# A two-block model on one core: head 0 of the delta rule and its decay among the gate projection's products

## The chip, the core and the metric

The kernel runs on one core of one Trainium2 chip. A core has a matrix engine (PE, whose weight loads are a row of their own, PEld), a vector engine (DVE), a scalar engine (ACT) that applies functions from a table, a general engine (POOL) and a queue engine (SP) that starts transfers. Each works through its own queue in order, and they meet through semaphores only. The metric is the device time of one execution in microseconds (us); lower is better.

## What is computed

Two blocks of a transformer-like model in float32, sequence 512, width 1024, and then a third block with four branches. The change lies in the second block's mixer, a gated delta rule with 8 heads of width 128:

```python
proj = h @ w_in                                  # 1024 -> 4096 + 16
qkv, z, b, a = jnp.split(proj, ...)              # 3072, 1024, 8, 8
qkv = jax.nn.silu(causal_conv(qkv, conv_w))      # 4 taps
beta = jax.nn.sigmoid(b)
g = -jnp.exp(a_log) * jax.nn.softplus(a + dt_bias)
# per head, in chunks:
gc = jnp.cumsum(g); decay = exp(gc_i - gc_j), lower triangle
a_mat = strict(k_beta @ k.T * decay)
sol = triangular_solve(a_mat + I, [v * beta, k_beta * exp(gc)])
# scan over chunks: v_new = u - w @ state; o = q_dec @ state + attn @ v_new; state update
o = rms_norm(o, out_norm) * silu(z)
y = o @ w_out
```

The kernel takes chunks of 128 positions, four per head, and solves the triangular system with an inverse that doubles its block size six times.

## The kernel before, in words

**Projection.** `gdn_in_pe` forms `gin`, 32 groups of 128 output rows (m = 0 to 31, two to a piece of weights n). A product of float32 is made from three products of high and low parts: `whi` is ACT's rounded copy of the weights (`act_ahead`), `wlo` DVE's remainder (`dve_ahead`), `gxhi` and `gxlo` the input. A group is 8 steps of three matmuls of 512 columns, 24 in all. Groups 0 to 23 are q, k and v; ACT copies each to `gpad`, DVE convolves into `gtmp`, ACT writes its silu to `qkv`. Groups 24 to 31 are the gate z; ACT writes its silu to `gz`. Weights pass through three buffers (`stage`, load0 to load2), so a piece's load starts when the piece three places ahead in `stream()` has been used. The buffers hold modulation weights ("ada") too, which DVE sums itself (`dve_ada`, eight operations) and PE reduces.

**Decay.** After group 31 comes `gba`, 24 matmuls for b and a. Then a chain over all engines: ACT copies (`ba`), PE transposes (`bat`), DVE and ACT form softplus and g, PE sums them (`gsum`), DVE and ACT form exponentials.

**Heads.** A head has 28 stages, 0 to 27. Stage 0: ACT squares q and k. Stage 1: PE totals them (`gq`, `gk`: 2 matmuls of 512 columns, recorded as 4) and spreads the decay (`bg`, `bb`); ACT takes ln and exp for both norms, POOL scales q and k (`kn`), DVE forms `kb` and the exponent `dt`, ACT two exponentials, the second of which frees the PSUM bank of `bg`. Stage 2: 8 products and 8 transposes into four banks (b1 to b4), then DVE and POOL form the matrix. Stage 3: POOL's first level, PE's transpose, with two filler matmuls (`pe_busy`) ahead of it for heads 0 and 4. Stages 4 to 15: the inverse, six levels, in turn 4 products (8 records) and 8 products (16 records, 8 in stage 15), with a copy by ACT and two additions by DVE between. Stage 16: 8 products. Stages 17 to 23: the recurrence, chunk after chunk. Stages 24 to 27: norm, transpose, gate.

**Order.** `gdn_rounds` lists rounds. Round r holds stage r - begin of every head under way, each engine goes round by round, and begin is 0, 2, 4, 6, 17, 19, 21, 23, which gives 51 rounds. Heads h and h + 4 share a lane of four tiles. DVE sums the modulation pieces 12 to 23 at the ends of the rounds. From round `TAIL` = 40 the output projection's first products go between. PSUM banks are handed out in turn by `take`: 7 of them in rotation, and the taker waits for whoever reads the bank's last content.

## Time and profile before

| what | us |
|---|---|
| median of 3 runs (lowest, highest) | 2980.37 (2973.99, 2980.59) |
| the profiled execution's own time | 2972.05 |
| its span | 2970.7 |
| gate products, first to last (m = 24 to 31) | about 831.5 to 875 |
| `gba` and the decay's chain | about 875 to 887.4 |
| rounds of the delta rule, until the last head's transpose | 887.4 to 1168.4 |

A timeline row begins with the start, then the length of a merged run of instructions, engine, line, operation, output <- inputs, the count (a float32 product of 128 columns is two records), and in brackets the idle time before it and who ended that. A row of the table of stretches has the stretch, its length, then busy time and count of PE, PEld, DVE, ACT and POOL, the granted clock of PE (1.00 is 2.4 GHz, 0.50 is 1.2 GHz), the transfers' share and GB/s.

### The profile page before, as it was taken

The page shows a single profiled execution, that of the slowest core. Times are in us where ns is not written, and L with a number is a line of the kernel's source. Part 1 is how long each engine was busy: PE and PEld are TensorE (multiplying, and loading weights), DVE is VectorE, ACT ScalarE, POOL GpSimd, SP SyncE. Part 2 cuts the span into 40 slices and gives each one's busy share as a digit, 9 for nine tenths or more (in the row PEclk, how much of TensorE's full clock was granted, in tenths as well). Part 3 has the DMA queues.
Part 4 walks back from the last instruction along what each step waited for, and adds up shares of the span by engine and source line. Part 5 has one row for each costly group of instructions (what it writes and reads, how often), then busy time and mean ns, then how long its engine had stood idle before and what let it go on. Part 6 is the DMA issues. An engine that isn't in the chain of part 4 may idle for free. (4 is left out here: it accounts for less than half of the span.)

```text
span 2970.7 us, 35911 instructions
## 1 busy us (share of the span) xinstructions
PE 2799.7 (94%) x14515; PEld 2295.3 (77%) x14515; DVE 1705.3 (57%) x2729; ACT 1236.6 (42%) x2032; POOL 248.5 (8%) x225
## 2 busy tenths in 40 slices
PE   7999999999998989899999998999999998999998
PEld 5777788787877888688877775788788766788886
DVE  6786553537846775443578886433425387644344
ACT  3665321224333344233477775422233355432222
POOL 0000000000005441100000000122100003100000
PEclk9999999999999999899999999999999999999999
DMA  5243253422231110344599993211231214322321
GB/s 231 87 147 114 107 194 126 181 74 85 114 121 57 58 43 29 110 172 161 190 332 351 354 369 137 85 47 61 100 104 46 85 40 152 128 86 78 114 82 68
DMA packets 72092, 387.61 MB, mean 130 GB/s; under 512 B 8234, under 2 KB 9934, under 8 KB 36174
## 3 DMA queue, kind: packets, MB, share of 16 engines
q1 hardware_dynamic: 58512, 349.20, 32.4%
q10 hardware_dynamic: 10382, 26.07, 2.5%
q0 software_dynamic: 3024, 9.98, 1.0%
q8 instruction: 115, 1.88, 0.3%
q14 instruction: 59, 0.48, 0.1%
HBM read 368.43 MB, written 22.03 MB: 131 GB/s over the span
## 5 line engine op out<-in xcount | busy, mean ns | idle before, releaser
L340 DVE TENSOR_TENSOR wlo<-stage,whi 128x1024 fp32r<-128x1024 f32 (+3 forms) x504 | 532.0, 1095 | 332.4 <-ACT whi L352 330.1
L352 ACT ACTIVATE whi<-stage 128x1024 fp32r<-128x1024 f32 (+3 forms) x504 | 440.7, 922 | 229.6 <-PE ps L642 202.7
L642 PE MATMUL ps<-whi,mxhi 128*128 128x512 f32 (+1 forms) x528 | 204.5, 387 | 10.8 <-DVE wlo L340 8.7
L642 PE MATMUL ps<-bxhi,whi 128*128 128x512 f32 x480 | 199.9, 416 | 11.1 <-DVE y0lo L340 4.0
L642 PE MATMUL ps<-whi,mxlo 128*128 128x512 f32 (+1 forms) x528 | 197.9, 375 | 0.0
L642 PE MATMUL ps<-wlo,mxhi 128*128 128x512 f32 (+1 forms) x528 | 197.9, 375 | 0.0
L642 PE MATMUL ps<-bxhi,wlo 128*128 128x512 f32 x480 | 189.6, 395 | 0.0
L642 PE MATMUL ps<-bxlo,whi 128*128 128x512 f32 x480 | 189.1, 394 | 0.0
L340 DVE TENSOR_TENSOR wlo<-more,whi 128x1024 fp32r<-128x1024 f32 (+1 forms) x126 | 142.2, 1171 | 44.6 <-ACT whi L352 43.7
L348 DVE SCALAR_TENSOR_TENSOR part<-stage,small,part 128x256 f32<-128x256 f32 x259 | 151.2, 584 | 9.2
L642 PE MATMUL ps<-gwide 128*128 128x128 f32 x1088 | 134.7, 283 | 13.9 <-POOL gwide L340 10.9
L642 PE MATMUL ps<-lxhi,whi 128*128 128x512 f32 x352 | 140.6, 399 | 2.7 <-DVE lxlo L348 1.6
L642 PEld LDWEIGHTS ps<-gwide 128*128 128x128 f32 x1088 | 129.2, 198 | 16.7 <-POOL gwide L340 13.5
L642 PE MATMUL ps<-fxhi,whi 128*128 128x512 f32 x352 | 138.6, 394 | 2.4 <-DVE fxlo L348 1.2
L352 ACT ACTIVATE whi<-more 128x1024 fp32r<-128x1024 f32 (+1 forms) x126 | 121.1, 1011 | 40.5 <-PE ps L642 36.0
L642 PE MATMUL ps<-fxhi,wlo 128*128 128x512 f32 x352 | 137.2, 390 | 0.0
L642 PE MATMUL ps<-lxhi,wlo 128*128 128x512 f32 x352 | 137.2, 390 | 0.0
L642 PE MATMUL ps<-fxlo,whi 128*128 128x512 f32 x352 | 137.2, 390 | 0.0
L642 PE MATMUL ps<-lxlo,whi 128*128 128x512 f32 x352 | 137.2, 390 | 0.0
L642 PEld LDWEIGHTS ps<-whi,mxhi 128*128 128x128 f32 x528 | 100.0, 189 | 39.7 <-DVE wlo L340 16.5
L642 PEld LDWEIGHTS ps<-bxhi,whi 128*128 128x128 f32 x480 | 91.4, 190 | 31.6 <-issue 9.1
L642 PEld LDWEIGHTS ps<-whi,mxlo 128*128 128x128 f32 x528 | 100.1, 190 | 18.2
(602 smaller groups left out, 6233.5 us busy)
## 6 DMA issues: line engine op xcount, KB each, us to landing
stage<-in_gu SPq DMA_DIRECT2D x92, 1024.0 KB, 5.1
stage<-in_ada SPq DMA_DIRECT2D x40, 1024.0 KB, 4.9
more<-in_gu SPq DMA_DIRECT2D x40, 1024.0 KB, 6.8
stage<-in_dn SPq DMA_DIRECT2D x26, 768.0 KB, 4.4
stage<-in_dn SPq DMA_DIRECT2D x19, 1024.0 KB, 6.6
stage<-in_gin SPq DMA_DIRECT2D x16, 1024.0 KB, 4.9
stage<-in_gt SPq DMA_DIRECT2D x16, 1024.0 KB, 5.0
more<-in_dn SPq DMA_DIRECT2D x13, 1024.0 KB, 6.3
```

The costliest lines, as they stand in the source:

```text
L340: return e.do.tensor_tensor(out, x, y, op)
L348: return e.do.scalar_tensor_tensor(out, x, c, y, op0, op1)
L352: return e.do.activation(out, x, f, **kw)
L642: return self.p.do.matmul(out, lhsT, rhs, start=start, stop=stop, skip_group_check=True)
```

## The change

`gba` moves ahead of the gate's products. The gate's 64 steps (`feed` takes so many) are dealt out: 4, the transposes, 8, the sums, 4, and then 3 behind each of head 0's stages 0 to 15, which all engines now run there. Head 0 has a lane of its own in the tiles of `gtmp` (`gmore`), in the gate part five banks rotate (0 to 4) while the gate's groups have 5 and 6, the gate's silu on ACT stands at stages given by a table, and `begin` becomes -16, 0, 2, 4, 6, 17, 19, 21: 49 rounds, heads 0 and 4 now in different phases of the same stretch. The stages' bodies move unchanged into `gdn_pe_stage`, `gdn_act_stage`, `gdn_dve_stage` and `gdn_pool_stage`.

```diff
+        if n == 11:
+            w("gba", [0])
...
+        L.lane = [more[0:4], wide[4:8], wide[8:12], wide[12:16]]
+        L.ak, L.at = [more[4]] + low[5:8] + low[0:4], [more[5]] + low[13:16] + low[8:12]
+        L.state = [more[6]] + wide[0:3]
...
-        for k, _ in enumerate(self.pe_gemm("gin", "gin", range(16), L.X, self.normed("n3"), lead=2, busy=3)):
+        for k, _ in enumerate(self.pe_gemm("gin", "gin", range(12), L.GX, self.normed("n3"), lead=2, busy=3)):
...
+        self.banks(range(5))
+        gate = self.pe_gemm("gin", "gin", range(12, 16), L.GX, self.normed("n3"), at=(5, 6))
...
+        feed(4)
         ps, vacant = self.take("bat")
...
+        feed(8)
         ps, vacant = self.take("gsum")
...
+        feed(4)
+        for st in range(16):
+            self.gdn_pe_stage(L, 0, st)
+            feed(3)
+            if st == 10:
+                self.pe_ada(1, 11)
...
+        self.act_ahead("gin", 13, False)
+        fin(23)
         self.pin("natural_log_exp_and_others")
...
+        gate(24, ACT.Copy)
         a.wait_ge(V("ksc"))
         act(a, L.sm(4), L.sm(4), ACT.Exp).then_inc(*A.up("ksc"))
         act(a, L.small[:, 5:7, :], L.small[:, 2:4, :], ACT.Exp).then_inc(*A.up("dec"))
+        gate(25, ACT.Copy)
+        for st in range(16):
+            self.gdn_act_stage(L, 0, st)
+            if st == 0:
+                self.act_ahead("gin", 14, False)
+            if st == 1:
+                self.pin("silu_and_others")
+                for m in (0, 1):
+                    a.wait_ge(A(("gz", m)))
+                    act(a, L.sz[:, m, :], L.sz[:, m, :], ACT.Silu).then_inc(*A.up(("gz", m)))
+            if st in self.GATES:
+                gate(self.GATES[st], ACT.Silu)
+            if st == 5:
+                self.act_ahead("gin", 15, False)
...
+        for st in range(16):
+            self.gdn_dve_stage(L, 0, st)
+            if st == 1:
+                self.dve_ahead("gin", 14, False)
+            if st == 4:
+                for _ in self.dve_ada(1, 11):
+                    pass
+            if st == 6:
+                self.dve_ahead("gin", 15, False)
+            if st == 12:
+                self.dve_mod(1, 2)
...
+        for st in range(16):
+            self.gdn_pool_stage(L, 0, st)
...
-    SPLIT, TAIL, STAGES = 36, 40, 28
+    SPLIT, TAIL, STAGES = 34, 38, 28
+    GATES = {2: 26, 5: 27, 8: 28, 10: 29, 13: 30, 15: 31}
...
-        begin = []
-        for h in range(8):
-            begin.append(max(begin[h - 1] + 2 if h else 0, begin[h - 4] + 17 if h >= 4 else 0))
+        begin = [-16, 0]
+        for h in range(2, 8):
+            begin.append(max(begin[h - 1] + 2, begin[h - 4] + 17 if h >= 4 else 0))
```

PE before, head 0's stages 1 and 2 (`gwide` and `glow` are its lane, `ps0` to `ps6` the banks): nothing stands between them, and of b1 to b4 the last goes to the bank of `gq`, `ps0`.

```order
L642 MATMUL ps0<-gwide_7222,small_49 128x512 [waits s_pool,s_vector,s_scalar,s_matmuls]
L642 MATMUL ps1<-gwide_7222,small_49 128x512 [waits s_scalar]
L642 MATMUL ps2<-small_49,gwide_7222 128x128 x4
L642 MATMUL ps3<-small_49,glow_7223 128x128 [waits s_vector]
L642 MATMUL ps3<-small_49,glow_7223 128x128 x3
L642 MATMUL ps4<-gwide_7222,qkv_5746 128x128 [waits s_scalar,s_vector]
L642 MATMUL ps4<-gwide_7222,qkv_5746 128x128 x3
L642 MATMUL ps5<-qkv_5746 128x128 [waits s_pool]
L642 MATMUL ps5<-qkv_5746 128x128 x3
L645 MATMUL ps6<-small_49,qkv_5746 128x128 x4
L645 MATMUL ps0<-small_49,qkv_5746 128x128 x4
```

PE now, the same two stages (`gmore` is head 0's lane), the last matmuls of the nine between them and stage 2.

```order
L643 MATMUL ps2<-gmore_5753,small_49 128x512 [waits s_scalar]
L643 MATMUL ps3<-gmore_5753,small_49 128x512 [waits s_scalar]
L643 MATMUL ps4<-small_49,gmore_5753 128x128 x4
L643 MATMUL ps0<-small_49,gmore_5753 128x128 [waits s_vector]
...
L643 MATMUL ps5<-gxlo_5745,whi_55 128x512
L643 MATMUL ps5<-gxhi_5744,wlo_56 128x512
L643 MATMUL ps1<-gmore_5753,qkv_5746 128x128 [waits s_scalar,s_vector]
L643 MATMUL ps1<-gmore_5753,qkv_5746 128x128 x3
L643 MATMUL ps2<-qkv_5746 128x128 [waits s_pool]
...
L646 MATMUL ps3<-small_49,qkv_5746 128x128 x4
L646 MATMUL ps4<-small_49,qkv_5746 128x128 x4
```

Nine gate matmuls came in between, and b4 now goes to `ps4`, the bank of `bg`. `take` is called for all four banks before stage 2's first product, so that product waits for `bg`'s reader. Behind the gate's last product the rounds begin, with head 1 in the place that head 0 had (lane `gwide`), and b4 is again in `ps4`:

```order
L643 MATMUL ps1<-qkv_5746,gmore_5753 128x128 x4
L643 MATMUL ps2<-gwide_5751,small_49 128x512 [waits s_scalar]
L643 MATMUL ps3<-gwide_5751,small_49 128x512 [waits s_scalar]
L643 MATMUL ps4<-small_49,gwide_5751 128x128 x4
...
L643 MATMUL ps6<-qkv_5746,gmore_5753 128x128
L643 MATMUL ps0<-qkv_5746,gmore_5753 128x128
L643 MATMUL ps1<-gwide_5751,qkv_5746 128x128 [waits s_scalar,s_vector]
...
L646 MATMUL ps4<-small_49,qkv_5746 128x128 x4
```

Head 0's stages 16 and 17 (the rows with `qkv,gmore`) now stand ahead of and behind head 1's stage 1. On ACT, before, the last gate silu, `gba`'s copy and the first stage stood in one row; now the copies and splits of the weights stand among them:

```order
L353 ACTIVATE gz_5747<-ps6 128x512 [waits s_matmuls]
L353 ACTIVATE gmore_5753<-gsmall_5750 128x512
L353 ACTIVATE gmore_5753<-qkv_5746 128x512 x2
L353 ACTIVATE whi_55<-stage_50 128x1024 [waits s_load1]
L353 ACTIVATE whi_55<-stage_50 128x1024
L353 ACTIVATE gmore_5753<-ps2,small_49 128x512 [waits s_matmuls]
L353 ACTIVATE gmore_5753<-gmore_5753,small_49 128x512 [waits s_scalar]
L353 ACTIVATE gmore_5753<-ps3,small_49 128x512 [waits s_matmuls]
```

The two `whi` rows moved between head 0's stage 0 (squares) and its stage 1 (the four rows of ln and exp begin after them).

## Rows read from the trace of the kernel before

**Rows 1.** The page's first part: busy time, share, instructions of each engine.
```profile
PE 2799.7 (94%) x14515; PEld 2295.3 (77%) x14515; DVE 1705.3 (57%) x2729; ACT 1236.6 (42%) x2032; POOL 248.5 (8%) x225
```

**Rows 2.** Table of stretches from the decay's chain to the last head's transpose.
```profile
881.00:887.40 6.40, 1.05 (x8) 0.84 (x8) 3.67 (x16) 2.87 (x10) 0.00 (x0) 0.87 0.00 0
887.40:894.80 7.40, 6.28 (x21) 4.05 (x21) 1.65 (x4) 3.14 (x5) 2.54 (x2) 0.65 0.00 0
894.80:944.00 49.20, 38.38 (x253) 32.03 (x254) 31.48 (x57) 23.42 (x40) 24.62 (x21) 0.93 0.12 44
944.00:988.20 44.20, 41.93 (x371) 41.23 (x369) 39.32 (x51) 8.96 (x15) 24.73 (x22) 1.00 0.20 72
988.20:1048.50 60.30, 51.83 (x399) 46.26 (x400) 39.86 (x78) 28.69 (x61) 25.80 (x22) 1.00 0.15 53
1048.50:1067.50 19.00, 17.29 (x136) 15.65 (x135) 13.13 (x28) 10.71 (x28) 9.29 (x8) 1.00 0.16 56
1067.50:1124.00 56.50, 50.85 (x422) 50.27 (x420) 44.60 (x64) 18.97 (x58) 24.74 (x22) 0.94 0.11 39
1124.00:1168.40 44.40, 40.05 (x323) 38.01 (x322) 23.84 (x49) 24.35 (x81) 7.46 (x7) 1.00 0.13 48
```

**Rows 3.** Timeline of PE: decay's sums, head 0's stages 1, 2 and 3.
```profile
884.28 0.63 PE L642 MATMUL ps<-gsmall,small 128*128 128x32 f32 x4 [2.25 <-DVE gsmall L344]
887.44 3.75 PE L642 MATMUL ps<-gwide,small 128*128 128x512 f32 x4 [2.53 <-ACT gwide L352]
...
894.77 1.16 PE L642 MATMUL ps<-gwide,qkv 128*128 128x128 f32 x8 [1.08 <-DVE gwide L340]
...
897.53 1.88 PE L642 MATMUL ps<-small 128*128 128x512 f32 x4
901.62 0.66 PE L645 MATMUL ps<-small,gwide 128*128 128x128 f32 x4 [2.21 <-POOL gwide L340]
```

**Rows 4.** Timeline of ACT and DVE for head 0's stages 0 and 1.
```profile
886.15 0.63 ACT L352 ACTIVATE gwide<-gsmall 128x512 f32<-128x512 f32 x1 [0.34 <-DVE gsmall L340]
...
896.33 0.58 ACT L352 ACTIVATE gwide<-ps 128x512 f32<-128x512 f32 x1
...
894.03 0.69 DVE L340 TENSOR_TENSOR gwide<-qkv,ps 128x512 f32<-128x512 f32 x1 [5.71 <-POOL qkv L340]
```

**Rows 5.** The same stages of head 2, at full clock: PE, then ACT.
```profile
917.31 1.88 PE L642 MATMUL ps<-gwide,small 128*128 128x512 f32 x4
...
923.61 3.51 PE L642 MATMUL ps<-gwide 128*128 128x128 f32 x16 [2.29 <-POOL gwide L340]
926.95 1.06 PE L642 MATMUL ps<-gwide,qkv 128*128 128x128 f32 x8
927.85 1.06 PE L642 MATMUL ps<-qkv 128*128 128x128 f32 x8
...
918.37 0.69 ACT L352 ACTIVATE gwide<-ps,small 128x512 f32<-128x512 f32 x1 [0.27 <-PE ps L642]
...
924.79 0.58 ACT L352 ACTIVATE gwide<-ps 128x512 f32<-128x512 f32 x1
```

**Rows 6.** Projection products on PE, fourteen apart, and a split of weights on ACT.
```profile
877.38 0.39 PE L642 MATMUL ps<-gxhi,whi 128*128 128x512 f32 x1
...
880.55 0.39 PE L642 MATMUL ps<-gxhi,wlo 128*128 128x512 f32 x1
...
842.88 2.00 ACT L352 ACTIVATE whi<-stage 128x1024 fp32r<-128x1024 f32 x2
```

**Rows 7.** PE where a projection's product follows small products.
```profile
1153.44 0.48 PE L642 MATMUL ps<-gyhi,whi 128*128 128x512 f32 x1
1153.75 0.40 PE L642 MATMUL ps<-gylo,whi 128*128 128x512 f32 x1
```

**Rows 8.** DVE on one modulation piece, and the landing of `in_gin` transfers.
```profile
846.63 3.61 DVE L348 SCALAR_TENSOR_TENSOR part<-stage,small,part 128x256 f32<-128x256 f32 x7
...
DMA to landing us min/median/max: 4.7/4.9/10.4
```

More of the change, by code:

```diff
@@ L1557, in gdn @@
         self.banks(range(7))
+        wide, low = self.at("gwide", [P, 16, 512], 46), self.at("glow", [P, 16, 512], 20)
+        more = self.at("gmore", [P, 9, 512], 94)
+        wide, low, more = ([t[:, i, :] for i in range(t.shape[1])] for t in (wide, low, more))
+        L.lane = [more[0:4], wide[4:8], wide[8:12], wide[12:16]]
+        L.ak, L.at = [more[4]] + low[5:8] + low[0:4], [more[5]] + low[13:16] + low[8:12]
+        L.state = [more[6]] + wide[0:3]
+        L.GX = L.X
+        L.X = tuple(self.at(n, [P, 8, 512], o, F32R) for n, o in (("gyhi", 62), ("gylo", 70)))
+        self.wrg, self.shifted, self.wrs = self.spare[:, 0:64], self.spare[:, 64:128], self.spare[:, 128:136]
+        self.count = self.at("count", [P, P], 101.25)[:, :]
+        L.rounds = self.gdn_rounds()
         self.gdn_in_pe(L)
@@ L1561, in gdn @@
         self.gdn_in_pool(L)
-        self.fence = [s.now() for s in (self.P, self.A, self.V, self.G)]
-        wide, low = self.at("gwide", [P, 16, 512], 46), self.at("glow", [P, 16, 512], 20)
-        more = self.at("gmore", [P, 9, 512], 94)
-        slots = [t[:, i, :] for t in (wide, low, more) for i in range(t.shape[1])]
-        slots = slots[0:40]
-        L.lane = [slots[4 * i:4 * i + 4] for i in range(4)]
-        L.ak, L.at = slots[20:24] + slots[16:20], slots[28:32] + slots[24:28]
-        L.state = slots[32:36]
-        L.X = tuple(self.at(n, [P, 8, 512], o, F32R) for n, o in (("gyhi", 62), ("gylo", 70)))
-        self.wrg, self.shifted, self.wrs = self.spare[:, 0:64], self.spare[:, 64:128], self.spare[:, 128:136]
-        self.count = self.at("count", [P, P], 101.25)[:, :]
-        self.banks(range(7))
-        L.rounds = self.gdn_rounds()
         self.gdn_pe(L)
@@ L1590, in gdn_in_pe, with feed @@
         self.pe_total("xs3", self.sq, self.V(("f0", "t", 6)), more=self.last_square, busy=2)
-        for k, _ in enumerate(self.pe_gemm("gin", "gin", range(16), L.X, self.normed("n3"), lead=2, busy=3)):
-            if k in (95, 143, 191, 239):
+        for k, _ in enumerate(self.pe_gemm("gin", "gin", range(12), L.GX, self.normed("n3"), lead=2, busy=3)):
+            if k in (95, 143, 191):
                 self.pe_ada(1, 6 + k // 48 + (k > 94))
-        for _ in self.pe_gemm("gba", "gba", [0], L.X, self.normed("n3")):
+        for _ in self.pe_gemm("gba", "gba", [0], L.GX, self.normed("n3")):
             pass
+        self.banks(range(5))
+        gate = self.pe_gemm("gin", "gin", range(12, 16), L.GX, self.normed("n3"), at=(5, 6))
+        def feed(count):
+            for _ in range(count):
+                next(gate)
+        feed(4)
         ps, vacant = self.take("bat")
@@ L1615, in fin @@
             act(a, L.qkv[:, m, :], L.tmp[m % 6], ACT.Silu).then_inc(*A.up(("fin", m)))
-        for n in range(16):
+        for n in range(12):
             self.act_ahead("gin", max(n, 1))
@@ L1620, in gdn_in_act @@
                 use = ("gin", m)
-                if m == 24:
-                    fin(23)
                 a.wait_ge(P_(use))
-                if m >= 24:
-                    act(a, L.sz[:, m - 24, :], self.bank(use)[:, :], ACT.Silu).then_inc(*A.up(free(use), ("gz", m - 24)))
-                    continue
                 if m >= 3:
@@ L1633, in gdn_in_act @@
                     fin(m - 1)
+        self.act_ahead("gba", 0)
+        a.wait_ge(P_(("gba", 0)), A(("fin", 18)))
+        act(a, L.tmp[0][0:16, :], self.bank(("gba", 0))[0:16, :], ACT.Copy).then_inc(*A.up(free(("gba", 0)), "ba"))
+        self.act_ahead("gin", 13, False)
+        fin(23)
         self.pin("natural_log_exp_and_others")
-        self.act_ahead("gba", 0)
-        a.wait_ge(P_(("gba", 0)))
-        act(a, L.tmp[0][0:16, :], self.bank(("gba", 0))[0:16, :], ACT.Copy).then_inc(*A.up(free(("gba", 0)), "ba"))
         a.wait_ge(V("softplus"))
@@ L1643, in gdn_in_act, with gate @@
         act(a, L.s3(0), L.ba[:, :, 0:8], ACT.Exp, scale=-1.0).then_inc(*A.up("beta"))
+        def gate(m, f):
+            use = ("gin", m)
+            a.wait_ge(P_(use))
+            act(a, L.sz[:, m - 24, :], self.bank(use)[:, :], f).then_inc(*A.up(free(use), ("gz", m - 24)))
+        gate(24, ACT.Copy)
         a.wait_ge(V("ksc"))
@@ L1730, in gdn_pe @@
         done = self.gdn_ada(L)
-        tri, ident, ones = self.c("tri"), self.c("ident"), self.c("ones")
-        p.wait_ge(*self.fence)
+        self.banks(range(7))
         for r, live in enumerate(L.rounds):
@@ L1985, in gdn_pool, with gdn_pool_stage @@
+    def gdn_pool(self, L):
+        g, G, V, A, P_ = self.g, self.G, self.V, self.A, self.P
+        g.wait_ge(P_(("gin", 31)))
+        for live in L.rounds:
+            for h, st in live:
+                self.gdn_pool_stage(L, h, st)
+    def gdn_pool_stage(self, L, h, st):
         g, G, V, A, P_ = self.g, self.G, self.V, self.A, self.P
```

490 lines of the change are left out of this document (250 added, 240 removed).

## The prediction

> **What bounds the kernel now.** I read the page's first part, then a table of stretches over the delta rule, then the timelines of PE, ACT and DVE where the heads begin. The first part [rows 1] shows PE busy for 94% of the span, so a change pays only by what PE waits, or by what it runs at the lower clock. The stretches [rows 2] give both. From 881.0 to 1168.4, 287.4 us, PE is busy for 247.7 and idle for 39.8. The idle time is 5.4 + 1.1 us in the decay's chain and head 0's first stages, 10.8 while heads 1 to 3 join (894.8 to 944.0), 2.3 with four heads in their inverses, 8.5 while heads 4 to 6 join, 1.7 in the two rounds to head 7's stage 2, and 5.7 + 4.4 behind. The granted clock is 0.65 in the 7.4 us from 887.4, which means mostly 1.2 GHz: the four records of stage 1's totals take 3.75 us there and 1.88 for head 2 [rows 3, 5]. PE has the same products in both kernels; the sum below is one of waits and of clock, told in stretches.
>
> **Gate part, after.** Its 64 steps take 43.5 us in either kernel (14 matmuls are 3.17 us apart, so 0.2264 each [rows 6], times 192) and drop out. Between them now come:
> - Head 0's stages 1 to 15. Stage 1 is two totals, 1.7, and 16 records; eight records take 0.90 [rows 5], so 3.5. Stage 2 is 2.7 (894.77 to 897.53 [rows 3]). Stage 3's transposes 0.4, and 136 records for stages 4 to 15, 15.2. Together 21.8 us.
> - Head 0's two filler matmuls, 1.9 us [rows 3]. Before, they ran in time in which PE waited for POOL anyway (2.2 us more behind them). Now they stand among products and cost their full length.
> - The decay's transposes and sums, 1.05 us of PE [rows 2], no longer with waits of 2.3 and 2.5 us around them [rows 3]. I cost these waits at nothing: 4, 8 and 4 steps, 2.7, 5.4 and 2.7 us, cover them, while the chain's links are of 1 to 3 us even with ACT's splits of the weights (2.0 [rows 6]) between.
> - Switching. A projection's product behind small ones begins the next 0.31 us later instead of 0.23 [rows 7]: 17 returns to the gate's products at 0.1 are 1.7, bounds 0.8 and 4.
> - One wait that isn't covered, ahead of stage 2. Count from `gba`'s end. PE comes to stage 1 at 14.4 (16 steps, transposes, sums, three steps) and through it and three more steps to 20.0. ACT does head 0's copy and squares from 12.9 until 14.5, and then, behind them in its queue, the two splits of piece 14, until 16.5. Only then ln and exp. For head 2, from the first ln to the end of the exponential that frees the bank of `bg` is 924.79 + 0.58 - 918.37 = 7.0 us [rows 5]. Stage 2's first product waits for this end now, since its fourth bank is that of `bg`; before, head 0 waited only for `kb`, which was ready about 2.2 us sooner (894.03 + 0.69 against 896.33 + 0.58 [rows 4]). So PE starts at 23.5 and waits 3.5 us, bounds 2.5 and 4.5.
> - The pairs of stages of the inverse have no such wait. Each has 2.1 us of gate products behind it, and needs ACT's copy (0.6) or one addition by DVE (0.7 [rows 4]) and POOL's product, which starts ahead. DVE's piece 11 (4.0 us [rows 8] with its first operation) lies behind stage 2, where DVE has nothing for 9 us.
>
> Sum: 21.8 + 1.9 + 1.0 + 1.7 + 3.5 = 29.9 us.
>
> **From the gate's last product to the next head's stage 2.** Before: from the last `gba` product (880.55 + 0.39 [rows 6]) to 894.77, 13.8 us. After, from gate 31's end: head 0's stage 16 runs at once (1.8), ACT copies it (until 2.5), then head 1's copy and squares, and the first total can start 1.3 us after that copy starts (887.44 - 886.15 [rows 3, 4]), at 3.8. The first ln follows 1.06 later (917.31 to 918.37 [rows 5]), and 7.0 on, at 11.9, the bank of `bg` is free. So 11.9, of which PE waits 2.0 and 3.9. Together the two places give 29.9 + 11.9 - 13.8 = **+28.0**.
>
> **Heads 2, 3 and 4 join** as 1, 2 and 3 did, in 49.2 us [rows 2]. Head 2's stage 2 waits for the bank of `bg` as well now, +0.9. Head 0's recurrence and last transpose come in here, 30 records, 3.3 us of PE, in a stretch with 10.8 us idle; I take half of it as hidden, bounds none and all: +1.6. Head 4's fillers stood in a wait before and stand in full rounds now: +1.0, bounds 0 and 1.9. Together **+3.5**.
>
> **The end.** Up to head 7's stage 2 the rounds are alike. Behind it everything of one head is missing compared with before, since the two rounds from 1048.5 to 1067.5 fall away and heads 5 to 7, not 4 to 7, are in the inverse. A head is 3.5 + 2.7 + 0.4 + 15.2 + 1.8 (stage 16) + 2.9 (26 records of the recurrence) + 0.4 = 26.9 us of PE, and the join's wait of 1.7 goes with it. With three heads instead of four between a head's product and its next one, waits of the other engines show more; I take +1.3, bounds 0 and 6. Together **-27.3**.
>
> **Clock.** The waits of 3.5 and 3.9 us are longer than the two of 2.2 to 2.3 us behind which the totals of head 1 and the 16 records at 923.61 ran slow: 3.51 us, where eight take 0.90 [rows 5], so 1.7 too much. I take one such fall behind each of the two, 1.5 each, **+3.0**, bounds 0 and 5. That the slow start at 887.4 is gone is in the 11.9 already.
>
> Trace against page: the Trainium skill, page "TensorE: Matmul & The Clock Gate", section "HAM oscillation — how this bites in real kernels", says that the penalty of re-warming is paid anew at each idle gap that is long enough. By that rule closing the gap at 881 should pay twice, for the wait and for the clock. The row agrees that the clock fell there, and the answer turns on whether the two new waits count as such gaps.
>
> **Sum:** 28.0 + 3.5 - 27.3 + 3.0 = +7.2 us, on the profiled execution's 2972.05 (span 2970.7). That execution was 8.3 us under the median of the runs, so I put the difference on the median: 2980.4 + 7.2 = 2987.6.
>
> **Rivals.**
> *The tail keeps its length (slower).* In the 56.5 us from 1067.5 DVE is busy 44.6 and PE 50.9, eight rounds [rows 2]: 5.6 and 6.4 us a round. One head's inverse less takes 1.3 us a round from PE and 0.7 from DVE: 5.1 against 4.9. If the rounds are then led by DVE's queue, with the modulation pieces at each round's end and the additions behind them, a round takes some 5.8, and 0.7 times eight, 5.6 us, of the saving is lost. It decides once DVE's chain exceeds 5.1 us a round. For it: PE waited for DVE in this stretch already. Against: with four heads from 944.0 DVE is 89% busy and PE waits 2.3 us only. Sum: 7.2 + 5.6 - 1.3 = +11.5, 2991.9.
> *Piece 15 lands late (slower).* Its buffer comes free when DVE has done piece 11, about 6 us behind stage 2's end. Landing takes 4.9 us, 10.4 at most [rows 8]; ACT reaches its split at about 12. At 10.4 ACT stands 4.4 us with head 0's copies queued behind it, PE some 3: +10, 2990.5. It decides from a landing of 7 us or so.
> *The waits close (faster).* If ACT's and POOL's queues run ahead so that the two waits are of 1 us each, the clock then stays (-3.0), head 0's recurrence is hidden whole and the fillers too: 7.2 - 2.5 - 2.9 - 3.0 - 1.6 - 1.0 = -3.8. To be faster by over 0.3% the joining heads, with 10.8 us of waits, would have to give 5 us as well, say 2971. The granted clock of 0.93 in the join [rows 2] would then be 1.00. This is the way in which the rule of the Trainium skill named above would work for the change. Against it: those waits are POOL's for one head's matrix (2.2 us [rows 3]), a chain that the change doesn't touch.
> *It doesn't do what it says.* That head 0's chain isn't hidden would show as waits between the stages in the gate part; at 1 us for each of 12 it is +12. I see no link longer than its cover, and count it to the slower cases.
>
> **Chances.** 0.3% is 8.9 us, about what a measurement of this kernel can tell from no change. The forecast, with its own range from 2978 to 2991, has 0.55. The tail has 0.2, late weights or uncovered stages 0.12, closing waits 0.13, of which most ends within 0.3%. Of the forecast's own range a part lies over 2989.3. Faster by over 0.3%: 0.08. Within: 0.57. Slower: 0.35. The low ends of all bounds give 26.1 + 0.9 - 28.6 + 0 = -1.6, the high ends 31.3 + 6.1 - 22.6 + 5.0 = +19.8, which they won't all reach at once. The range that should hold the time 8 times in 10 is 2974 to 2998, on the low side as far as the closing waits and the spread of the runs ask.
>
> **What would show it.** Steps in the profile of the changed kernel: the stretch from `gba`'s end to gate 31's end is 43.5 + 29.9 = 73.4 us; PE waits 3.5 us ahead of the first `gmore,qkv` products, ended by ACT's exponential of a PSUM bank, and 3.9 us ahead of head 1's; no other wait over 0.5 us in the gate part; from there to head 1's stage 2 11.9; to head 4's stage 2 about 52.7; from head 7's stage 2 to its last transpose 100.9 + 19.0 - 27.3 = 92.6. The forecast is wrong if a stage of the inverse waits on ACT, which stands behind a gate's silu or a piece not landed; if the granted clock stays at 1.00 through both waits; or if the last 92.6 us are nearer to 97.

## The result

| kernel | median, us | lowest to highest | ratio to before, 95% interval |
|---|---|---|---|
| before | 2979.06 | 2973.99 to 2983.97 (19 runs) | |
| after | 2985.49 | 2977.46 to 2993.62 (19 runs) | 1.0022 (1.0014 to 1.0030) |

The change makes the kernel slower by 6.4 us of median. The interval of the ratio gives 4.2 to 8.9 us, which doesn't hold zero and lies within 0.3%. 7.2 us had been forecast.

The two profiled executions are further apart than that, 2970.7 and 2988.4 us of span. The part of the program ahead of the gate's projection is the same code in both, and the first product of `gin` begins at 699.1 before and at 705.7 after: 6.6 us of the 17.7 lie there and say nothing about the change. From that product to head 7's last transpose (1168.4 and 1188.0) it is 469.3 and 482.3 us, +13.0, and behind it 1.9 less. The profiled execution of the kernel before was also 7.0 us below its own median (2972.05 and 2979.06). So the profiles tell where time goes; how much it is has to come from the medians.

The table of stretches of the kernel after, cut at the same events as [rows 2]: `gba`'s end, head 0's stage 2, the end of gate 31, head 1's stage 2, those of heads 4, 5 and 7, and the last transpose. The columns are those of [rows 2].

```profile
843.40:866.90 23.50, 20.09 (x96) 15.40 (x94) 9.44 (x24) 13.63 (x25) 2.54 (x2) 0.99 0.11 43
866.90:918.90 52.00, 51.49 (x299) 44.47 (x300) 18.18 (x26) 11.75 (x18) 12.34 (x11) 0.97 0.21 81
918.90:931.20 12.30, 6.20 (x42) 4.89 (x40) 5.72 (x14) 8.03 (x14) 2.49 (x2) 1.00 0.00 0
931.20:986.00 54.80, 43.58 (x270) 37.87 (x271) 29.48 (x56) 24.21 (x49) 24.64 (x21) 0.84 0.13 43
986.00:1053.70 67.70, 64.15 (x544) 61.36 (x543) 56.77 (x82) 21.03 (x41) 31.84 (x28) 1.00 0.16 60
1053.70:1095.20 41.50, 34.49 (x229) 30.68 (x230) 24.04 (x52) 18.77 (x42) 18.80 (x16) 0.88 0.15 52
1095.20:1188.00 92.80, 82.26 (x645) 79.25 (x644) 63.14 (x107) 39.23 (x130) 26.78 (x24) 0.94 0.16 58
```

| stretch | forecast, us | measured, us |
|---|---|---|
| `gba`'s end to the end of gate 31 | 73.4, and 1.5 for the clock | 75.5 |
| to head 1's stage 2 | 11.9 | 12.3 |
| heads 2, 3 and 4 join | 52.7, and 1.5 for the clock | 54.8 |
| head 4's stage 2 to head 7's | 104.5 (as before) | 109.2 |
| head 7's stage 2 to the last transpose | 92.6 | 92.8 |

Four of the five lie within 0.6 us. The one that had been taken as unchanged is 4.7 us longer. The places of the waits show in PE's timeline of the kernel after (start, length, instruction, and in brackets the idle time ahead and who ended it), the first at head 0's stage 2, then head 1's stages 1 to 3, then head 5's stages 2 and 3 and, at 1065.00, head 6's stage 1.

```profile
866.89 2.05 PE L643 MATMUL ps<-gmore,qkv 128*128 128x128 f32 x8 [3.40 <-ACT gmore L353]
868.72 1.64 PE L643 MATMUL ps<-qkv 128*128 128x128 f32 x8
...
922.68 1.99 PE L643 MATMUL ps<-gwide,small 128*128 128x512 f32 x4 [1.85 <-ACT gwide L353]
...
931.16 1.84 PE L643 MATMUL ps<-gwide,qkv 128*128 128x128 f32 x8 [4.26 <-ACT qkv L353]
932.79 1.91 PE L643 MATMUL ps<-qkv 128*128 128x128 f32 x8
...
939.70 1.09 PE L646 MATMUL ps<-small,gwide 128*128 128x128 f32 x4 [3.79 <-POOL gwide L341]
...
1053.71 1.13 PE L643 MATMUL ps<-gwide,qkv 128*128 128x128 f32 x8 [1.71 <-ACT gwide L353]
...
1064.30 0.91 PE L646 MATMUL ps<-small,gwide 128*128 128x128 f32 x4 [3.27 <-POOL gwide L341]
1065.00 3.34 PE L643 MATMUL ps<-gwide,small 128*128 128x512 f32 x4
```

Head 0's stage 2 waits 3.40 us where 3.5 was forecast; head 1's stages 1 and 2 wait 1.85 and 4.26 where 2.0 and 3.9 was. From 866.9 to 918.9 PE is busy for 51.49 of 52.00 us: the thirteen stages of head 0 that follow among the gate's products make PE wait 0.5 us between them. Eight records behind each of the two long waits take 2.05 and 1.84 us, behind the wait of 1.71 they take 1.13. The totals at 1065.00 take 3.34 us, at 1.2 GHz for most of it, where those of [rows 5] take 1.88.

The name in brackets is a guess of the profile. At head 1's stage 2 it is another ACT instruction (`qkv`), but PE starts 0.26 us behind the end of the exponential that reads `bg`'s bank there (930.32 + 0.58), as at head 0 (866.05 + 0.58, then 866.89).

ACT's timeline around the first wait, and where piece 15 arrives:

```profile
856.15 0.63 ACT L353 ACTIVATE gmore<-gsmall 128x512 f32<-128x512 f32 x1
856.67 1.15 ACT L353 ACTIVATE gmore<-qkv 128x512 f32<-128x512 f32 x2
857.71 1.99 ACT L353 ACTIVATE whi<-stage 128x1024 fp32r<-128x1024 f32 x2
859.60 0.68 ACT L353 ACTIVATE gmore<-ps,small 128x512 f32<-128x512 f32 x1
...
865.51 0.63 ACT L353 ACTIVATE gmore<-gmore 128x512 f32<-128x512 f32 x1 [3.24 <-DVE gmore L349]
866.05 0.58 ACT L353 ACTIVATE gmore<-ps 128x512 f32<-128x512 f32 x1
...
885.46 2.01 ACT L353 ACTIVATE whi<-stage 128x1024 fp32r<-128x1024 f32 x2 [1.53 <-DMA stage<-in_gin]
887.37 0.58 ACT L353 ACTIVATE gmore<-ps 128x512 f32<-128x512 f32 x1
```

The two splits of piece 14 stand between the squares and the first ln, and the exponential that reads `bg`'s bank from PSUM (866.05) is the last thing before PE starts, both as the prediction has it. From the ln's start (859.60) to that exponential's end it is 7.03 us, 7.0 had been taken. Piece 15 makes ACT wait 1.53 us, and the copy behind its split holds PE for 0.40 us only, at 888.00. So the rival of late weights doesn't decide here.

### The profile page after: what moved, and what is told of

It is laid out like the page before. It is cut to its first block and busy times, and to the rows that moved or that the text cites. A ratio compares the mean times of both kernels' runs of the same rounds, so it can differ in the third digit from the quotient of the medians.

```text
span 2988.4 us, 35917 instructions
## 1 busy us (share of the span) xinstructions
PE 2815.2 (94%) x14515; PEld 2307.4 (77%) x14515; DVE 1701.9 (57%) x2729; ACT 1240.2 (41%) x2036; POOL 249.4 (8%) x225
## 3 DMA queue, kind: packets, MB, share of 16 engines
q8 instruction: 115, 1.88, 0.3%
## 5 line engine op out<-in xcount | busy, mean ns | idle before, releaser
L643 PE MATMUL ps<-gwide 128*128 128x128 f32 x816 | 107.0, 291 | 9.9 <-POOL gwide L341 7.0
L643 PEld LDWEIGHTS ps<-wlo,mxhi 128*128 128x128 f32 x528 | 100.2, 190 | 15.7
```

Of the source, the lines that this page charges most:

```text
L643: return self.p.do.matmul(out, lhsT, rhs, start=start, stop=stop, skip_group_check=True)
```

## The experiments

Theory A: what makes the change slower are waits that have moved rather than gone. Stage 2 takes four PSUM banks with one wait, so it starts when the slowest reader of the four is done; and with these waits the clock falls. Rival B: head 0 among the gate's products is dear in itself (fillers, switching, ACT's splits). Rival C: moving the decay costs time. Rival D: the last rounds, with three heads in their inverses, are led by DVE and give the head back.

Each kernel was timed against the kernel before on its chip, medians of this one and of that given as "this against that".

### Fillers for heads 1 and 5 instead of 0 and 4

```diff
-            self.pe_busy(b, {0: 2, 4: 2}.get(h, 0))
+            self.pe_busy(b, {1: 2, 5: 2}.get(h, 0))
```

> The changed kernel with the two filler matmuls ahead of stage 3's transposes given to heads 1 and 5 instead of 0 and 4. Theory: the fillers now stand where PE waits for POOL (head 1's and 5's stage 3) and no longer among products. Head 0's 1.9 us in the gate part go, head 4's cost up to 1.9 us goes, and head 1's and head 5's waits of 3.8 and 3.3 us shrink to 1.9 and 1.4 without moving what follows; fewer falls of the clock in the joining rounds, 1 to 3 us more. Against the kernel before: +6.4 - 1.9 - 1.0 - 2 = +1.5 us, ratio 1.0005. Rival: the fillers do not touch the clock, only their own length counts: +3.5 us, ratio 1.0012. Rival: they cost nothing at either place: +6.4 us, ratio 1.0021.

Measured: 2981.73 against 2978.77, ratio 1.0011 (1.0001 to 1.0022). PE's timeline at head 0's stage 3:

```profile
870.36 0.67 PE L646 MATMUL ps<-small,gmore 128*128 128x128 f32 x4 [1.80 <-POOL gmore L341]
```

Without the fillers PE waits for POOL for as long as they took (two of [rows 3]'s kind, 1.9 us). Three steps of the gate's products, 2.0 us, don't cover POOL's first level. So the fillers in the gate part cost nothing, and the prediction's 1.9 us is right as a length and wrong as a cause. The ratio is lower than after's by 0.0011, with intervals that overlap, and its interval holds the theory's 1.0005 and both rivals, 1.0012 and 1.0021: what the fillers are worth at heads 1 and 5 isn't decided.

### A wait for each bank where it is first written

```diff
-            p.wait_ge(V(("kb", h)), *v1, *v2, *v3, *v4)
+            p.wait_ge(V(("kb", h)), *v1)
...
-            p.wait_ge(G(("qn", h)))
+            p.wait_ge(G(("qn", h)), *v2)
...
+            p.wait_ge(*v3)
...
+            p.wait_ge(*v4)
```

> The changed kernel in which stage 2 waits for each of its four PSUM banks only where it first writes it, not for all four ahead of its first product. Theory: both new waits of PE contain 2.2 us for the bank of bg. The wait in the gate part becomes 3.4 - 2.2 = 1.2 us, that at head 1's stage 2 becomes 4.3 - 2.2 = 2.1 us, and the end of stage 2 comes as much sooner, since the fourth bank is written 2.2 us behind the first. Against the kernel before: +6.4 - 4.4 = +2 us, ratio 1.0007, less a fall of the clock or two. Rival: the bank was free anyway and the wait is that for kb: no change, waits of 3.4 and 4.3 us, ratio 1.0021.

Measured: 2970.23 against 2978.77, ratio 0.9970 (0.9961 to 0.9980): 8.5 us faster than before, with an edit of four lines. PE's timeline at stage 2 of heads 0 and 1:

```profile
864.66 1.16 PE L643 MATMUL ps<-gmore,qkv 128*128 128x128 f32 x8 [1.01 <-DVE gmore L341]
865.65 1.06 PE L643 MATMUL ps<-qkv 128*128 128x128 f32 x8
...
924.83 1.16 PE L643 MATMUL ps<-gwide,qkv 128*128 128x128 f32 x8 [1.87 <-DVE gwide L341]
```

Both waits are shorter by 2.39 us, they now end with DVE's `kb`, which is the data, and the records behind them run at 2.4 GHz: 1.16 and 1.06 us where after has 2.05 and 1.64, and 1.16 at head 1 where it has 1.84. With head 1's second eight (1.91 in after, 1.06 here) that is 4.8 us of waiting and 3.0 of clock. From after's +6.4 to this kernel's -8.5 it is 14.9, so nearly half lies elsewhere. The profile shows where: 103.1 us from head 4's stage 2 to head 7's, where after's two profiles have 109.2 and 106.5, and 50.0 in the joins for 54.8 and 53.2. One place of the first kind is shown further down, in the kernel before. I had expected a gain at these two waits only, and a kernel that stays 2 us slower than before.

### ACT's split of piece 14 behind head 0's stage 1

```diff
-            if st == 0:
+            if st == 1:
                 self.act_ahead("gin", 14, False)
-            if st == 1:
```

> The changed kernel in which ACT splits piece 14 of the gate's weights behind head 0's stage 1 instead of ahead of it. Theory: ln and exp start 2.0 us sooner (less where PE's totals come last: the first total can't start before 14.4 us behind the last gba product, so the first ln at 15.5 instead of 16.5), PE's wait ahead of head 0's stage 2 becomes 3.4 - 1.0 = 2.4 us. Piece 14 is wanted some 15 us later, so nothing else moves. Against the kernel before: +5.4 us, ratio 1.0018. Rival: the queue of ACT had nothing to do with the wait: 3.4 us as before.

Measured: 2979.27 against 2978.77, ratio 1.0005 (0.9995 to 1.0016). PE's timeline at head 0's stage 2:

```profile
860.94 1.42 PE L643 MATMUL ps<-gmore,qkv 128*128 128x128 f32 x8 [2.58 <-ACT gmore L353]
862.15 1.91 PE L643 MATMUL ps<-qkv 128*128 128x128 f32 x8
```

The splits had taken 1.99 us of ACT ahead of the ln, and taking them away shortens PE's wait by 0.82. Behind a wait of 2.58 us the clock falls too: the first eight records take 1.42, the next 1.91. The wait is within 0.2 us of the 2.4 expected. The time is not: 1 us less than after had been expected, and the medians give 5.9 less (+0.5 for +6.4), with intervals that overlap a little. The profile too is shorter, above all in the joins and up to head 7's stage 2 (52.6 and 105.7 us for 54.9 and 109.2), which the edit doesn't touch, so what of it is chance stays open.

### All three edits

> The changed kernel with all three edits: fillers at heads 1 and 5, banks waited for one by one, piece 14's split behind stage 1. Theory: the gate part's wait is 3.4 - 2.2 - 1.0 = 0.2 us, head 1's 2.1 us, the gate part 43.5 + 21.8 + 1.0 + 3.5 (switching as measured) + 0.2 = 70 us instead of 75.4. Sum against the kernel before: +6.4 - 3.2 - 2.2 - 2.9 - 3 (clock) = -5 us, ratio 0.9983. Rival: what is gained comes back as waits of the joining heads, which are led by POOL and not by where they begin: between 0 and +3 us.

Measured: 2974.83 against 2978.77, ratio 0.9984 (0.9974 to 0.9994). By the medians that is 4.6 us worse than the bank edit alone; the two intervals share only 0.9974 to 0.9980. PE's timeline at head 0's stages 2 and 3, then DVE's:

```profile
858.37 1.16 PE L643 MATMUL ps<-gmore,qkv 128*128 128x128 f32 x8 [0.20 <-DVE gmore L341]
...
868.00 1.11 PE L646 MATMUL ps<-small,gmore 128*128 128x128 f32 x4 [4.65 <-POOL gmore L341]
```

```profile
861.48 3.46 DVE L341 TENSOR_TENSOR wlo<-stage,whi 128x1024 fp32r<-128x1024 f32 x2 [2.13 <-ACT whi L353]
864.86 1.27 DVE L341 TENSOR_TENSOR gmore<-ps,gmore 128x512 f32<-128x512 f32 x2
```

Stage 2 starts nearly at once. But DVE's remainder of piece 14 stands ahead of stage 2 in DVE's queue. It needs ACT's split, which now comes later; DVE waits 2.13 us, works 3.46 on the remainder, and only then forms head 0's matrix from the products that had been ready. POOL follows, and PE waits 4.65 us at stage 3, with no fillers there. One half of a split was moved and the other was not. With the split moved alone this cost nothing, since stage 2 came later and its products were not waiting. So the -5 us expected, against -3.9 measured, was met by luck: stage 2's wait is the 0.2 us of the theory, but the 4.65 us were in no term of it.

### Only the decay among the gate's products

The decay stays where the change puts it (4 steps, the transposes, 8, the sums, 4), then the other 48 steps follow in one piece; all heads run in the 51 rounds of the kernel before, with `begin`, `SPLIT` and `TAIL` as there, and head 0's stages leave the gate part on ACT, DVE and POOL too (not shown):

```diff
-        for st in range(16):
-            self.gdn_pe_stage(L, 0, st)
-            feed(3)
-            if st == 10:
-                self.pe_ada(1, 11)
+        feed(32)
+        self.pe_ada(1, 11)
+        feed(16)
...
-        begin = [-16, 0]
-        for h in range(2, 8):
-            begin.append(max(begin[h - 1] + 2, begin[h - 4] + 17 if h >= 4 else 0))
+        begin = []
+        for h in range(8):
+            begin.append(max(begin[h - 1] + 2 if h else 0, begin[h - 4] + 17 if h >= 4 else 0))
```

> One half of the change alone: the decay's projection and chain stand among the gate's products (4, 8, 4 steps), the other 48 steps run in one piece, and all eight heads run in the 51 rounds as in the kernel before (head 0 in the lane gmore, its fillers in stage 3 as before). Theory: between the last gate product and head 0's stage 2 now lie a silu and a table load (1.9 us), copy and squares (1.3), the totals to the first ln (1.1) and 4.8 us to kb, and no wait for a bank that matters: 9.1 us instead of 13.8, while 1.05 us of PE work moved ahead. -3.7 us against the kernel before, ratio 0.9988, -5 with a fall of the clock less. Rival: the two waits ahead of the totals are all that counts and the longer silu and table load eat them: 0 us.

Measured: 2975.46 against 2979.22, ratio 0.9988 (0.9979 to 0.9997). PE's timeline behind the gate's last product:

```profile
886.27 1.98 PE L643 MATMUL ps<-gmore,small 128*128 128x512 f32 x4 [3.15 <-ACT gmore L353]
...
892.36 1.16 PE L643 MATMUL ps<-gmore,qkv 128*128 128x128 f32 x8 [2.32 <-DVE gmore L341]
```

Rival C falls: this half of the change gains 3.8 us, since the waits of 2.3 and 2.5 us around the sums are gone [rows 3] and a single one of 3.15 stands ahead of stage 1. From the last projection product to stage 2 it is 9.2 us here (883.13 to 892.36) and 13.8 before, 9.1 had been expected. By subtraction of medians the other half, head 0's stages in the gate part with the new round order, loses the rest, 10.2 us between this kernel's -3.8 and the change's +6.4.

### The waits filled with products, at the change's own times

```diff
+            if h < 2:
+                p.wait_ge(*v1)
+                self.pe_busy(b1, 3)
             p.wait_ge(V(("kb", h)), *v1, *v2, *v3, *v4)
```

It adds six matmuls whose result is overwritten, inside the two long waits.

> The changed kernel with three filler matmuls (2.8 us at full clock) in the first bank of stage 2 for heads 0 and 1, inside PE's waits of 3.4 and 4.3 us; nothing else is changed and no wait goes. Theory of the clock: the low clock behind these two waits (heads' products of 1.16 us took 2.05 and 1.84) and in the rounds behind them is what the waits cost beyond their length; held busy, PE stays at full clock there, and the time falls by 2 to 5 us: against the kernel before +3 us, ratio 1.001. Rival: the falls come from the joining heads' own waits and are a matter of chance: +6.4 us as the changed kernel, ratio 1.0021.

Measured: 2982.04 against 2979.22, ratio 1.0007 (0.9998 to 1.0016). PE's timeline at stage 2 of heads 0 and 1, and the table's row of the joins:

```profile
867.02 1.13 PE L643 MATMUL ps<-gmore,qkv 128*128 128x128 f32 x8 [0.79 <-ACT gmore L353]
...
930.13 1.13 PE L643 MATMUL ps<-gwide,qkv 128*128 128x128 f32 x8 [0.74 <-ACT qkv L353]
```

```profile
930.10:981.80 51.70, 39.46 (x271) 34.69 (x272) 29.55 (x57) 24.05 (x49) 24.58 (x21) 0.93 0.12 42
```

The bank still ends both waits, and head 0's stage 2 starts 161.1 us behind the first product of `gin`, as in after; the lengths change: 1.13 for 2.05 and 1.84. The joins take 51.7 us at a granted clock of 0.93, after's two profiles have 54.8 at 0.84 and 53.2 at 0.91. The slowdown goes from 6.4 to 2.8 us, which puts the two falls of the clock at 3.6. The intervals of the two ratios overlap by 0.0002, so the size is rough (3.0 had been forecast).

### The bank edit in the kernel before

The same four lines, nothing of the change.

> The kernel before with the one edit that the changed kernel took well (stage 2 waits for each bank where it first writes it). Theory: before, head 0's fourth bank was that of gq and free in time, and of the others heads 2 and 3 (and 4 to 6 with their second or third bank) meet the bank of bg, where PE has other work up to 1 us: -1 to -3 us, ratio 0.9995. So the bank was a cost of the changed order above all. Rival: the edit helps any order alike: -9 to -15 us, ratio 0.996, and then it says nothing on the change.

Measured: 2974.62 against 2979.22, ratio 0.9984 (0.9975 to 0.9993). PE's timeline at stage 2 of heads 0 and 4:

```profile
894.18 1.16 PE L642 MATMUL ps<-gwide,qkv 128*128 128x128 f32 x8 [1.89 <-DVE gwide L340]
...
1009.63 1.06 PE L642 MATMUL ps<-gwide,qkv 128*128 128x128 f32 x8
1011.38 1.13 PE L642 MATMUL ps<-qkv 128*128 128x128 f32 x8 [0.70 <-issue]
```

and the same place, head 4's stage 2, in the kernel before (in the changed order head 5 stands there):

```profile
1010.87 1.13 PE L642 MATMUL ps<-gwide,qkv 128*128 128x128 f32 x8 [1.70 <-ACT gwide L352]
```

Head 0's wait still ends with the data, DVE's `kb`, as [rows 3] has it (1.89 us here, where stage 1 ran faster, 1.08 there). Head 4's of 1.70 us is a bank's, and falls to 0.70 behind the first products. So both kernels pay for the single wait, before 4.6 us and after 14.9; 1 to 3 had been expected for before. With the edit in both, the changed order is no longer the slower one: 0.9970 / 0.9984 = 0.9986. This is the test between theory A and rival B, and A stands as far as the loss goes: it hangs on how stage 2 waits for its banks. That the change then gains is not shown. The two intervals overlap, the kernels ran on two chips, and the changed kernel with the bank edit and two fillers moved, further down, has 0.9984 as well, the same as before with the edit.

### Banks, fillers for heads 1 and 5, and the gate's steps dealt by need

```diff
-            feed(3)
+            feed(6 if st in (1, 2) else 2 if st > 3 and st % 2 == 0 else 3)
...
-    GATES = {2: 26, 5: 27, 8: 28, 10: 29, 13: 30, 15: 31}
+    GATES = {2: 26, 3: 27, 6: 28, 9: 29, 13: 30, 15: 31}
```

with the bank edit and the fillers of the first experiment. Six steps stand behind stages 1 and 2, where ACT's and POOL's chains are longest, two behind stages with the shorter ones.

> The changed kernel with the banks waited for one by one, the gate's steps dealt out as 3, 6, 6, 3 and then 2 and 3 in turn behind stages 0 to 15, the gate's silus on ACT moved to where their groups then end, and the fillers at heads 1 and 5. Theory: real products take the place of head 0's fillers and of the last wait ahead of its stage 2: 1.9 + 1.0 us less in the gate part than with the banks alone, nothing else: -8.5 - 2.9 = -11 us against the kernel before, ratio 0.9962. Rival: two steps (1.4 us) do not cover ACT's copy or POOL's level and the inverse begins to wait, up to 0.5 us for each of six stages: -8 us, ratio 0.9972.

Measured: 2965.41 against 2979.22, ratio 0.9955 (0.9941 to 0.9968), 5 runs of it: 13.8 us faster than before and the best version here. Its table of stretches:

```profile
836.00:858.00 22.00, 22.00 (x105) 17.25 (x104) 7.94 (x23) 12.26 (x22) 2.55 (x2) 1.00 0.11 45
858.00:904.20 46.20, 45.73 (x287) 40.49 (x286) 20.28 (x28) 12.87 (x20) 12.33 (x11) 1.00 0.24 92
904.20:914.10 9.90, 6.18 (x42) 4.84 (x40) 3.52 (x8) 6.65 (x10) 2.49 (x2) 1.00 0.01 2
914.10:961.60 47.50, 37.88 (x274) 32.09 (x275) 31.70 (x63) 25.24 (x52) 24.59 (x21) 1.00 0.13 45
961.60:1065.20 103.60, 95.38 (x772) 88.62 (x771) 79.94 (x131) 39.80 (x83) 50.52 (x44) 0.99 0.17 62
1065.20:1157.70 92.50, 81.98 (x646) 78.95 (x644) 63.82 (x109) 39.19 (x130) 26.77 (x24) 0.94 0.16 58
```

From `gba`'s end to head 0's stage 2 PE is busy throughout. The gate part and the stretch to head 1's stage 2 take 78.1 us where after's take 87.8, and the joins 47.5 at a clock of 1.00 where after's take 54.8 at 0.84. The last stretch is 92.5 us, and 92.5 to 93.6 in every kernel with the 49 rounds.

### The same without any fillers

```diff
-            self.pe_busy(b, {1: 2, 5: 2}.get(h, 0))
+            self.pe_busy(b, 0)
```

> The kernel with banks one by one and the gate's steps dealt out 3, 6, 6, 3, 2, 3 ..., but with no filler matmuls at any head's stage 3. Nothing waits for a filler: all it can do is keep PE's clock up while it waits for POOL at heads 1 and 5. Theory that fillers hold the clock: without them PE waits 3.8 and 2.3 us there instead of 2.0 and 0.4 and the clock falls behind it; 1 to 3 us longer than with them, ratio 0.9963 against the kernel before. Rival: they do nothing at full clock: -13.8 us as with them, ratio 0.9955.

Measured: 2968.09 against 2978.17, ratio 0.9967 (0.9953 to 0.9981). PE's timeline at head 1's stage 3, of this kernel and then of the one with fillers (the four records at 917.06):

```profile
924.71 1.08 PE L646 MATMUL ps<-small,gwide 128*128 128x128 f32 x4 [3.79 <-POOL gwide L341]
```

```profile
917.06 1.88 PE L643 MATMUL ps<-small 128*128 128x512 f32 x4
920.93 0.66 PE L646 MATMUL ps<-small,gwide 128*128 128x128 f32 x4 [2.00 <-POOL gwide L341]
```

The fillers sit inside a wait of 3.79 us, and without them the four transposes behind it take 1.08 us instead of 0.66. Against the kernel before on each chip the two are 3.7 us apart (-10.1 and -13.8) in the direction forecast, the joins take 49.3 us at a granted clock of 0.93 for 47.5 at 1.00, but the intervals overlap: what the fillers are worth isn't settled.

### The bank edit and the fillers, steps three by three

> The changed kernel with two edits: banks waited for one by one, and the fillers at heads 1 and 5; the gate's steps 3 by 3 as changed. It stands between the run with the banks alone (-8.5 us) and that with other steps as well (-13.8). Theory: in the gate part the fillers lay in time in which PE would have waited for POOL (1.8 us appeared in their place), so moving them gives nothing there, and up to 1.0 us at head 4 and 1 to 2 of clock at heads 1 and 5: -10 us, ratio 0.9966; the steps, which put products where the fillers were, give the remaining 3 to 4. Rival: the fillers' move is the gain and the steps give nothing: -13.8 us, ratio 0.9955.

Measured: 2973.06 against 2978.17, ratio 0.9984 (0.9974 to 0.9995). That is half of the 10 us expected, and no better than the bank edit alone (0.9970). In its profile too PE waits for POOL where head 0's fillers had been (1.86 us). The 10 us were the sum of two gains taken from medians, and they don't add up. Moving the fillers is not shown to gain anything by itself, and what the best version has over this one, 0.9955 to 0.9984 with intervals apart (though timed on two chips, each beside the kernel before), comes from dealing the steps and the silus that follow them, the only edits between the two. The size is less sure: 8.6 us by the ratios with 5 runs of the one, 5.0 by the medians of the kernel without fillers and of this one on the same chip, 3.5 by the two profiles, all of it ahead of head 1's stage 2.

This run also measures the bank edit a second time, with the fillers at heads 1 and 5 in both: from 1.0011 to 0.9984, 8.1 us. So in the changed order the edit is worth 8 to 15 us, and 4.6 in the order before.

### The kernel after, once more

No edit; a second profile of the changed kernel, to tell its own falls of the clock from chance.

> The changed kernel itself once more, as the measure of what a repeat gives beside the two others on the same chip, and for a second profile of it: the first had the low clock for 41 us between the last projection of q, k, v and the last transpose, the kernel before 20. If the falls are the change's own, the second shows over 30 us again and 480 us or more from the first projection product to the last head's transpose; if they were chance, some 20 to 25 and about 476. Time: +6.4 us, ratio 1.002.

Measured: 2984.83 against 2978.17, ratio 1.0027 (1.0014 to 1.0040). PE's timeline at the same places, and the table's rows from head 1's stage 2 to head 4's and on to head 7's:

```profile
859.48 2.05 PE L643 MATMUL ps<-gmore,qkv 128*128 128x128 f32 x8 [3.40 <-ACT gmore L353]
...
924.30 2.04 PE L643 MATMUL ps<-gwide,qkv 128*128 128x128 f32 x8 [4.41 <-DVE part L349]
...
932.70 0.63 PE L646 MATMUL ps<-small,gwide 128*128 128x128 f32 x4 [3.79 <-POOL gwide L341]
```

```profile
924.30:977.50 53.20, 40.95 (x270) 36.15 (x271) 29.49 (x56) 23.88 (x49) 24.62 (x21) 0.91 0.11 41
977.50:1084.00 106.50, 96.75 (x773) 90.47 (x772) 80.63 (x132) 39.82 (x83) 50.63 (x44) 0.97 0.17 60
```

The waits repeat to within 0.2 us, and the slow records right behind the two long ones too. Behind the third, of 3.79 us in both, the transposes take 0.63 us here and 1.09 in the first profile. So the falls at heads 0 and 1 belong to the change, and those at the third wait and behind head 5's stage 3 (1064.30; 0.63 us here behind the same 3.27) don't come every time. By the measure set beforehand the answer is between the two: from the first product of `gin` to the last transpose it is 478.8 us, where 480 or more was to mean the change and about 476 chance.

The same stretch in all profiles, in us, cut at the starts of stage 2 and at the last transposes. The kernel before takes 469.3, with the bank edit 468.4, with the decay alone moved 464.6.

| changed kernel | to head 0 | to head 1 | to head 4 | to head 7 | to the end | sum |
|---|---|---|---|---|---|---|
| as it is | 161.2 | 64.3 | 54.9 | 109.2 | 92.8 | 482.3 |
| once more | 161.2 | 64.8 | 53.2 | 106.5 | 93.2 | 478.8 |
| fillers at 1 and 5 | 161.0 | 64.2 | 51.9 | 105.4 | 93.0 | 475.6 |
| split moved | 160.4 | 64.1 | 52.6 | 105.7 | 92.9 | 475.7 |
| waits filled | 161.1 | 63.1 | 51.7 | 105.9 | 93.6 | 475.4 |
| banks one by one | 158.8 | 60.2 | 50.0 | 103.1 | 93.0 | 465.0 |
| banks, fillers | 158.8 | 60.5 | 47.6 | 103.6 | 92.5 | 462.9 |
| all three | 158.0 | 63.9 | 50.8 | 103.0 | 92.9 | 468.6 |
| banks, steps, fillers | 159.7 | 56.1 | 47.6 | 103.6 | 92.5 | 459.4 |
| banks, steps | 159.7 | 55.9 | 49.3 | 103.1 | 92.8 | 460.8 |

The five with one wait for four banks take 475.4 to 482.3 us, the five with a wait for each 459.4 to 468.6. The first profile of the changed kernel is the longest of all.

## Why the prediction was right

**The unhidden waits (28.0 us for two places).** Right in place, cause and size. 3.40 us for 3.5 at head 0, 1.85 + 4.26 for 2.0 + 3.9 at head 1, both to the end of the exponential that frees the bank of `bg`. The kernel that waits bank by bank removed 2.39 us at both. What the prediction passed over is that the single wait costs at other heads too, in both kernels: it has no term for head 4's 1.70 us before, and takes the joining heads but one as unchanged.

**The fillers (1.9 us in the gate part, 1.0 for head 4).** The first was right in length and wrong as a cost: in their absence PE waits 1.80 us for POOL. The sum wasn't touched. For the pairs of the inverse the prediction's cover of three steps holds; at stage 3, where POOL's first level comes in, it doesn't. It also said nothing of what head 1 loses when the fillers stay with head 0: a bare wait of 3.79 us in the joins.

**Switching, the splits, the inverse's stages.** The gate part took 75.5 us for 74.9 with the clock's 1.5. No other wait over 0.5 us stands in it, as forecast. In the best version, with no filler and no fall of the clock in the gate part, PE is busy for 67.7 us there, 1.4 more than the 43.5, 21.8 and 1.0 of the prediction's terms, where 1.7 had been taken for switching.

**The joins (+3.5).** 54.8 and 53.2 us in two profiles, for 54.2 with one fall of the clock. Head 2's stage 2 waits 0.79 us for the 0.9 forecast.

**The end (-27.3).** Right: 92.8 us for 92.6. Rival D, the tail that keeps its length, would have given 92.6 + 4.3 = 96.9; no kernel with the 49 rounds has more than 93.6.

**"Up to head 7's stage 2 the rounds are alike".** This is the step that was off. From head 4's stage 2 to head 7's it took 109.2 and 106.5 us in place of 104.5. PE's busy time there is 98.6 (64.15 + 34.49, 773 records) and 96.8 (773); the forecast had taken 944.0 to 1048.5 of before as its measure, at a clock near 1.00 [rows 2]. The records are the same work, so the longer busy time is the clock: 0.88 in the first profile from 1053.7. The prediction gave the clock two falls, behind the two waits that the change makes, and none here, where head 5's stage 3 waits 3.27 us bare. In the order before head 4 stands at this place with its fillers and waits 1.46 behind them: the prediction moved head 4 with its fillers and took the place it leaves as unchanged. How much that costs is another matter. In four other profiles with the single wait the stretch takes 105.4 to 106.5 us, and behind the same 3.27 us three of them have transposes of 0.63 us and not 0.91. So 0.9 to 2.0 us of the 4.7 come each time, and the rest is chance of the first profile.

**The clock (+3.0).** Right in sign and, as far as the intervals tell, in size at its two places: filling the waits gave 3.6 us back. The rule named in the prediction (the Trainium skill, page "TensorE: Matmul & The Clock Gate", section "HAM oscillation — how this bites in real kernels": the penalty of re-warming is paid anew at each long enough gap) spoke for the change as long as the gap's closing was all one looked at. The trace agrees with the rule and it worked against the change: the waits of 3.40 and 4.26 us count as gaps, and 2.05 and 1.84 us for eight records against 1.13 are its price. It fell behind shorter waits too: 1.42 and then 1.91 us behind one of 2.58.

**Sum.** The terms gave +7.2 and the medians +6.4. By the profiled executions it was +13.0 in the touched part, 5.8 more than the sum, and 4.7 of these are the stretch from head 4 to head 7. The second profile has +9.5. So the first alone would have overstated the change by twice. The waits agree to a few tenths because their cause was right. That the total agrees to 0.8 us is partly luck, since the clock moves one and the same kernel's profile by 3.5 us, and since the kernel before has one profile only, 7.0 us below its median.

**What stays open.** How much the fillers are worth at heads 1 and 5, since the three comparisons that bear on it have overlapping intervals and don't agree in sign. Why the bank edit with moved fillers (0.9984) is no better than the bank edit alone (0.9970) though its profile shows the same stage 2 and is 2.1 us shorter in the touched part. How much of the change's slowness is clock at heads 5 and 6: fillers at head 5's stage 3 went with other edits each time. And whether the changed order gains at all over the order before once both wait bank by bank.

## What to carry to other kernels

Where one step takes several buffers, wait for each just ahead of its first write. A single wait for all binds the step to the slowest reader of any of them, and a reordering elsewhere decides which that is; here four lines took the changed kernel from 6.4 us slower than before to 8.5 us faster. When a chain is put under cover, count the cover link by link, and deal it out by the links' lengths instead of evenly: even covers left 1.0 us open ahead of stage 2 with the banks apart, and 1.8 at stage 3 without its fillers, while the inverse's stages had some to spare. When one half of a pair of operations on two engines is moved past a queue, look at where the other half stands.

## What the runs showed that had not been expected

One wait for four banks instead of four cost 4.6 us before and 8 to 15 after, in a program in which PE is busy for 94%. At 1.85, 1.87 and 2.00 us ahead of head 1's first stages the best version kept a granted clock of 1.00 through the whole of the joins, where the waits of 1.85, 4.26 and 3.79 us of the kernel after left it at 0.84. That isn't a rule: in the kernel with all three edits the same waits of 1.85 and 1.87 us were followed by 1.79 us for eight records, and the joins had 0.91. And the same wait of 3.79 us, at the same instruction of the same kernel, was followed by slow transposes in one profile (1.09 us) and not in the other (0.63); of the four other profiles that have it, three are slow (1.08 or 1.09) and one isn't (0.63): between runs of one kernel the clock costs microseconds more or less with no difference in the work.
